# Reordering the first loads and the end of the attention stage in a three-block transformer kernel on one core

## The diff under test

Front: the constants tile is laid out anew, so that the identity matrix (128 columns) comes alone with the first loads, and all other constants come as one load (1,183 columns, 591.5 KB) on ScalarE's queue behind the rows; before, 287 columns came first and the other 1,024 (512 KB) among SyncE's loads. On ScalarE's queue the rows now come ahead of the low-rank weights (`w_lr`). TensorE waits for the constants ahead of the sum of squares, turns chunk 2 of the modulation after chunk 3, ScalarE rounds `w_lr` after taking the four chunks, and VectorE makes its low part ahead of the norm instead of behind it.

End of attention: the first spare product of the last half head stands ahead of the norm sum. ScalarE takes both later spare products, makes the last inverse norm and the tanh of `s_z` ahead of its eight tanh of the convolved tiles, which come last; VectorE copies the last head's output ahead of the last convolution, norms it (`a_out`, which waits for that inverse) ahead of its eight `s_xbc` steps, and multiplies `s_z` right behind them.

```diff
--- before.py
+++ after.py
@@ -82,8 +82,8 @@
 SLOT = 2048
 
 
-C_ID, C_ONE, C_SGN, C_EPS, C_IOTA, C_TRI, C_RANGE, C_SLOT, C_BLK, C_ROT, C_COS, C_SIN, C_FWD, C_BWD, C_END = np.cumsum(
-    [0, 128, 128, 1, 1, 4, 16, 4, 5, 128, 128, 256, 256, 128, 128]).tolist()
+C_ID, C_ONE, C_BLK, C_ROT, C_COS, C_SIN, C_FWD, C_BWD, C_SGN, C_EPS, C_IOTA, C_TRI, C_RANGE, C_SLOT, C_END = np.cumsum(
+    [0, 128, 128, 128, 128, 256, 256, 128, 128, 1, 1, 4, 16, 4, 5]).tolist()
 
 
 def constants():
@@ -475,8 +475,7 @@
                 to = early if r + done < 24 else first if r + done < P else loads
                 to.append((prow[at:at + k, (r + done) // P, :], m[done:done + k, :]))
                 done += k
-        early.append((con[:, 0:C_BLK], A["consts"][:, 0:C_BLK]))
-        loads.append((con[:, C_BLK:C_END], A["consts"][:, C_BLK:C_END]))
+        early.append((con[:, 0:P], A["consts"][:, 0:P]))
         loads.append((w_router[:, :, :], A["router_w"].rearrange(f_rows, p=P)))
         loads.append((router_b[:, :], A["router_bias"].rearrange("(o n) -> o n", o=1).to_broadcast([P, 16])))
         loads.append((w_small[:, 0, :, :], win[:, U_G:U_G + 16].rearrange(f_rows, p=P)))
@@ -726,10 +725,12 @@
             mod_chunk(0, FRONT[0], between=x_turned)
             mod_chunk(0, FRONT[1])
             mod_turn(0)
+            pe.wait_ge(sem("constants"), 16)
             norm_sum([sq[:, k, 0:T] for k in range(KT)], T, each=sem("sq_ready"))
             mod_turn(1)
             mod_chunk(0, FRONT[2])
-            mod_chunk(0, FRONT[3], between=lambda: mod_turn(2))
+            mod_chunk(0, FRONT[3])
+            mod_turn(2)
             mod_turn(3)
 
             h = lambda k: hh[:, k, T:TC]
@@ -1272,12 +1273,12 @@
                     if n + 1 < 2 * A_H:
                         half_linear(hb, TC, 1 - t)
                         marks["s_in", n + 1] = to_act.n
+                    else:
+                        spare.pop(0)()
                     if hd and t == 0:
                         a_values(hd - 1)
                     if hd and t == 1:
                         norm_sum([a_t[:, 0:T]], T)
-                    if n + 1 == 2 * A_H:
-                        spare.pop(0)()
                     a_turned(n)
 
 
@@ -1537,11 +1538,12 @@
             for dst, src in early:
                 act.dma_start(dst, src).then_inc(sem("conditions"), 16)
             act.dma_start(x_in, A["x"][0].rearrange("(t p) n -> p t n", p=P)).then_inc(sem("x_landed"), 16)
+            for dst, src in first:
+                act.dma_start(dst, src).then_inc(sem("first_rows"), 16)
+            act.dma_start(con[:, P:C_END], A["consts"][:, P:C_END]).then_inc(sem("constants"), 16)
+            act.dma_start(w_gate_up[:, :], A["gla_w_gate_up"][0]).then_inc(sem("gate_up_w"), 16)
             act.dma_start(w_lr[:, :, :], gin[:, 3072:3088].rearrange(f_rows, p=P), allow_slow_non_contiguous=True)\
                 .then_inc(sem("low_rank_w"), 16)
-            for dst, src in first:
-                act.dma_start(dst, src).then_inc(sem("first_rows"), 16)
-            act.dma_start(w_gate_up[:, :], A["gla_w_gate_up"][0]).then_inc(sem("gate_up_w"), 16)
 
             act.wait_ge(sem("dve_tile_taken"), 1)
             a(act.activation(cond_t[:, :], cols[:, 0:24], ACT.Tanh, scale=0.5), sem("cond_tanh"))
@@ -1557,12 +1559,12 @@
 
             take_mod()
             squares(lambda k: sq[:, k, 0:T], lambda k: (sem("dve_tile_taken"), marks["x_turned", k // 2]))
-            act.wait_ge(sem("low_rank_w"), 16)
-            act.activation(low_rank_parts[:, 0], w_lr[:, :, :], ACT.Identity).then_inc(sem("low_rank_high"), 1)
             take_mod()
             inverse(D)
             take_mod()
             take_mod()
+            act.wait_ge(sem("low_rank_w"), 16)
+            act.activation(low_rank_parts[:, 0], w_lr[:, :, :], ACT.Identity).then_inc(sem("low_rank_high"), 1)
             round_in(gla_h, mods[:, 0, 0:8])
             in_high_halves(0)
             take(g_lr[0:16, :], parts=16)
@@ -1851,22 +1853,21 @@
                         a_exps(n + 1)
                     if n + 1 < 2 * A_H:
                         take(s_pad[:, n + 1, :, 1:257], src=halves)
+                    else:
+                        spare.pop(0)()
                     if hd and t == 1:
                         inverse(P, load=False)
-                    if n + 1 == 2 * A_H:
-                        spare.pop(0)()
                     take(a_pt[:, hd % 2, :, t * P:(t + 1) * P], lambda ps: ps.rearrange("p (s t) -> p s t", s=4))
 
 
+            spare.pop(0)()
+            spare.pop(0)()
+            inverse(P)
+            a(act.activation(s_zt, s_z, ACT.Tanh, scale=0.5), sem("s_ztanh"))
             for j in range(8):
                 act.wait_ge(sem("s_conv"), j + 1)
                 a(act.activation(s_pad[:, j, :, 0:T], s_x[:, j, :].rearrange("p (s t) -> p s t", s=2), ACT.Tanh,
                                  scale=0.5), sem("s_tanh"))
-                if j == 6:
-                    spare.pop(0)()
-            a(act.activation(s_zt, s_z, ACT.Tanh, scale=0.5), sem("s_ztanh"))
-            spare.pop(0)()
-            inverse(P)
             for t in range(4):
                 take(s_xt[:, t, :], n=512)
             marks["s_xt"] = tiles.n
@@ -2043,9 +2044,9 @@
                                                   in1=x[:, k, :], op0=mul, op1=add))
 
 
-            norm(gains[:, 0, :])
             dve.wait_ge(sem("low_rank_high"), 1)
             tt(low_rank_parts[:, 1], w_lr[:, :, :], low_rank_parts[:, 0].bitcast(F32), sub, done=sem("low_rank_parts"))
+            norm(gains[:, 0, :])
             for i in FRONT[2:]:
                 take_mod(0, i)
                 dve.sem_inc(sem("first_shift"), 1)
@@ -2676,20 +2677,19 @@
                         a_out()
                     if n:
                         s_conv(n - 1)
+            a_attended(A_H - 1)
             s_conv(7)
+            a_out()
 
 
             for j in range(8):
                 dve.wait_ge(sem("s_tanh"), j + 1)
                 xs = s_x[:, j, :].rearrange("p (s t) -> p s t", s=2)
                 stt(xs, s_pad[:, j, :, 0:T], 1.0, xs, add, mul, done=sem("s_xbc"))
-                if j == 6:
-                    a_attended(A_H - 1)
+            dve.wait_ge(sem("s_ztanh"), 1)
+            stt(s_z, s_zt, 1.0, s_z, add, mul)
             ts(col_n, col_c[:, :, 64:P], -1.0, None, mul)
             ts(misc[:, 56:60], d_skip[:, :], 0.5, None, mul)
-            dve.wait_ge(sem("s_ztanh"), 1)
-            stt(s_z, s_zt, 1.0, s_z, add, mul)
-            a_out()
 
             def s_least(hd):
```

## The computation

```python
# front of block 1
cond = jax.nn.silu(c)
sh1, sc1, g1, sh2, sc2, g2 = jnp.split(cond @ ada_w[i] + ada_b[i], 6, axis=-1)
h = modulate(rmsnorm(x, norm_mix_g[i]), sh1, sc1)
...   # gla_mixer: proj = h @ w_in; a_lr @ w_gate_up
# block 3, end of the attention and start of the SSD
p = jax.nn.softmax(s, axis=-1)
return jnp.einsum('bhqk,bhkv->bhqv', p[:, :, 0] - lam * p[:, :, 1], vv)
...
o = rmsnorm_2(o.transpose(0, 2, 1, 3), subln_g) * (1.0 - lam_init)
...
xbc = jax.nn.silu(dwconv(xbc_pre, conv_w, conv_b)).astype(jnp.float32)
...
y = (y + d_skip[:, None] * xs) * jax.nn.silu(z)
...
g_m, g_a, g_s = jnp.split(jax.nn.sigmoid(gate_pre), N_BRANCH, axis=-1)
```

## The kernel as it stood

| what | value |
|---|---|
| median of 3 runs | 1841.29 us (1840.86 to 1841.86) |
| the profiled execution, its span | 1840.86 us, 1839.1 us |
| TensorE matmul / VectorE / ScalarE busy | 96% / 61% / 40% |
| mean granted TensorE clock | 0.984 of full |
| 1430 to 1440 us: TensorE busy | 9.39 of 10.0 us |
| 1440 to 1455 us: TensorE busy | 15.00 of 15.0 us |
| 1458.8 to 1478 us: TensorE, VectorE busy | 19.20, 17.57 of 19.2 us |

### Its profile

The page is one execution under the profiler, slowest core; times in us unless marked ns, Lnnn a source line. Parts: engine busy times, 40 slices in busy tenths (PEclk is TensorE's granted clock), DMA queues, the critical chain, the costliest instruction groups (busy, mean ns, idle before and its releaser), DMA issues.

```text
span 1839.1 us, 23862 instructions
## 1 busy us (share of the span) xinstructions
PE 1757.2 (96%) x9637; PEld 1395.3 (76%) x9637; DVE 1120.2 (61%) x1626; ACT 738.3 (40%) x967; POOL 0.2 (0%) x4
## 2 busy tenths in 40 slices
PE   5899999999998989999999998999999999999999
PEld 3796777777777857777767776996754877889998
DVE  3663554446886353744447886726865664549887
ACT  3432433335665233333344666333323433034443
POOL 0000000000000000000000000000000000000000
PEclk9999899999999999999999999999999999999999
DMA  9957577767886777677786891334551332445550
GB/s 332 292 184 265 202 275 279 282 276 259 328 311 222 229 256 247 229 276 283 281 322 238 338 349 41 91 116 159 186 181 46 100 107 92 138 167 182 184 178 24
DMA packets 179029, 392.98 MB, mean 214 GB/s; under 512 B 11365, under 2 KB 102232, under 8 KB 162536
## 3 DMA queue, kind: packets, MB, share of 16 engines
q1 hardware_dynamic: 177246, 390.10, 59.7%
q10 hardware_dynamic: 1674, 1.36, 0.2%
HBM read 390.39 MB, written 1.05 MB: 213 GB/s over the span
## 4 chain that ended last, share of the span: by engine, by line
PE 85%; DVE 6%; DMA 4%; ACT 3%; issue 1%; ACTq 0%; SPq 0%; DVEq 0%
PE bank L920 19%; PE bank L948 9%; PE bank L567 9%; PE bank L1359 7%; PE bank L1157 5%; PE bank L745 5%; PE bank L1370 3%; PE bank L932 3%; PE bank L594 3%; PE bank L611 2%; PE bank L703 2%; PE bank L627 2%; PE bank L963 2%; DMA ring<-in_gla_w_in_dram 2%; DMA ring<-in_ada_w_dram 1%; PE bank L1315 1%
## 5 line engine op out<-in xcount | busy, mean ns | idle before, releaser
L2237 DVE TENSOR_TENSOR parts<-ring,parts 128x2048 fp32r<-128x2048 f32 x144 | 329.1, 2291 | 168.3 <-ACT parts L1639 167.3
L920 PE MATMUL bank<-parts 128*128 128x512 f32 x1536 | 369.7, 400 | 9.6 <-DVE parts L2313 4.0
L1639 ACT ACTIVATE parts<-ring 128x2048 fp32r<-128x2048 f32 x144 | 275.2, 1917 | 227.9 <-PE bank L920 161.6
L920 PEld LDWEIGHTS bank<-parts 128*128 128x128 f32 x1536 | 292.9, 193 | 79.2 <-issue 18.3
L1454 ACT ACTIVATE work<-bank 128x256 f32<-128x256 f32 (+3 forms) x223 | 97.5, 446 | 418.6 <-PE bank L703 68.7
L948 PE MATMUL bank<-parts 128*128 128x512 f32 x768 | 179.4, 391 | 3.7 <-DVE parts L2262 3.7
L948 PEld LDWEIGHTS bank<-parts 128*128 128x128 f32 x768 | 143.4, 188 | 36.7 <-DVE parts L2262 4.1
L567 PE MATMUL bank<-hh,ring 128*128 128x256 f32 x640 | 141.2, 380 | 2.7 <-ACT hh L1501 2.4
L567 PEld LDWEIGHTS bank<-hh,ring 128*128 128x128 f32 x640 | 121.0, 190 | 21.6 <-issue 5.5
L1359 PE MATMUL bank<-parts 128*128 128x256 f32 x1056 | 128.6, 283 | 1.4 <-DVE parts L2784 1.4
L1359 PEld LDWEIGHTS bank<-parts 128*128 128x128 f32 x1056 | 127.6, 192 | 2.2 <-issue 2.2
(11 more groups left out here) (308 smaller groups left out, 2367.5 us busy)
## 6 DMA issues: line engine op xcount, KB each, us to landing
ring<-in_moe_w_gate_dram SPq DMA_DIRECT2D x64, 1024.0 KB, 6.3
ring<-in_moe_w_up_dram SPq DMA_DIRECT2D x64, 1024.0 KB, 7.6
ring<-in_moe_w_down_dram SPq DMA_DIRECT2D x64, 1024.0 KB, 6.4
ring<-in_ada_w_dram SPq DMA_DIRECT2D x48, 1024.0 KB, 7.4
ring<-in_w_in_dram SPq DMA_DIRECT2D x32, 1024.0 KB, 5.9
ring<-in_w_mod_dram SPq DMA_DIRECT2D x24, 1024.0 KB, 7.5
ring<-in_w_up_dram SPq DMA_DIRECT2D x22, 1024.0 KB, 5.1
ring<-in_gla_w_in_dram SPq DMA_DIRECT2D x12, 1024.0 KB, 8.4
```

The lines of the kernel that those rows point to most:

```text
L920: ins = pe.matmul(bank[:, :], xg[:, a_, k, tile * P:(tile + 1) * P], w[b_][:, j, :], start=k == 0 and n == 0, stop=k == KT - 1 and n == 2)
L1639: act.activation(moe_w[:, n % 3, 0, :], ring[:, g % RING, :], ACT.Identity)\
L2237: dve.tensor_tensor(moe_w[:, n % 3, 1, :], ring[:, (MOE_AT[layer] + AT[key]) % RING, :], moe_w[:, n % 3, 0, :].bitcast(F32), sub).then_inc ...
```

## On the chip

Change in run time: +0.64%.

The changed kernel took 1854.14 us (median; 1850.98 to 1858.89), the kernel before beside it 1841.29 us: a ratio of 1.0064, 95% interval 1.0044 to 1.0084. It is slower, by more than the forecast 8 us and above the upper end of the range, 1851.8 us. The ratios in this document are taken over all fast executions of two kernels and so differ a little from the quotient of two medians (1.0070 here). Single executions of the changed kernel spread over 8 us, so the places are read from the traces, each stretch measured from one TensorE instruction to another. The line number of one and the same instruction differs by a few from kernel to kernel.

A forecast was written before the change was run, and what follows sets the result against it. TensorE bounds the end of the attention, the load of weights the front. The late chain adds 9.2 us and the front takes off 1.2: 1841.3 + 9.2 - 1.2 = 1849.3 us, range 1845.8 to 1851.8.

The forecast's parts named there:

- the forecast 8 us: Whole kernel: slower, 1841.3 + 9.2 - 1.2 = 1849.3 us; chance of slower 0.91, same 0.05, faster 0.04.
- the serial chain from that norm sum to the transposes: End of attention: table loads, logarithm, exponential, gate tanh, eight tanh, one VectorE step; 10.5 us, from about 1454 to 1464.9.
- full again right behind: Behind the late transposes: TensorE is full at once, so some 9.2 us of the 9.5 us delay reach the end.
- 0.3 us of bank wait: At the SSD input transposes: about 0.3 us of bank wait falls away, taken off the 9.5 us later start.
- the forecast 1.2 us of the front: Front: filling the DMA dip gains about 2.4 us, moved constants cost about 1.3, norm behind four chunks; 1.2 us off.
- The early spare product: End of attention: put ahead, it fills a wait of about 1 us, so the norm sum is there at about 1454.
- 5 us of earlier rows: Front: TensorE turns the rows up to 5 us earlier than 19.16 us, but the load of weights bounds this stage.

## Review

### Why the prediction was right in direction and chain, and wrong in what follows the wait

**Main cause.** The whole change took 12.9 us more (1854.14 against 1841.29). The stretch at the end of the attention, from the third head's value products to the 64 products behind the first row products, took 12.2 us more (44.96 against 32.73 us), and the end of the attention changed alone made the kernel slower by a ratio of 1.0076 (1.0051 to 1.0100). With that part changed, but ScalarE's eight tanh back ahead of the last inverse norm and VectorE's norm of the last head back behind its eight steps, the same stretch took 32.89 us and the kernel 1.0005 (0.9988 to 1.0022) of the time before. So the order of that chain is the cause: work that nothing in TensorE's next steps needed (the inverse norm, its table loads, the tanh of the gate, the norm of the last head) was put ahead of the eight tanh and eight VectorE steps that the transposes wait for, and it hangs on a norm sum that TensorE makes only at the very end. TensorE then stood idle for 11.2 us, where before those steps had been done 5.6 us ahead of the transposes.

**The chain was foreseen, and sized 0.7 us too short.** The prediction gave the serial chain from that norm sum to the transposes 10.5 us; TensorE's wait was 11.2 us. It let ScalarE's eight tanh set the pace and added one VectorE step, 6.0 us in all. But each tanh takes 0.66 us and each step of VectorE 0.73, so the eight steps end the chain: 5.8 us from the start of the first step to the transposes, and 6.6 us with the first tanh. The prediction's own figures do not quite close either: a norm sum at 1454 us and 10.5 us of chain give 1464.5 us, not the 1464.9 it names, and 1464.9 us is 9.7 us behind 1455.23, not 9.5. The transposes started 10.5 us later.

**The step that failed: what follows the wait.** The prediction had TensorE "full again right behind" the wait, with 0.3 us of bank wait (TensorE waiting for ScalarE to free a PSUM bank) given back, so that 9.2 us would reach the end. But TensorE's granted clock had fallen to half (0.50, 1.2 GHz): the sixteen transposes took 3.68 us, and from their start to the row products it was 5.96 us, where the kernel before needed 4.21 us with a bank wait of 0.52 us among them. These 1.75 us and the 10.5 us by which the transposes started late make the 12.2 us. With TensorE kept busy by extra products in the wait, the granted clock stayed at 1.00, the transposes took 1.97 us, the row products came 3.53 us behind their start, and the stretch was 2.15 us shorter than with the same order and an idle TensorE. So the bank wait does fall away, by 0.7 us (4.21 less 3.53) and not 0.3, and the clock costs 2.4 us in the full change (5.96 less 3.53) and about 2 us between those two runs. This is shown in the stretch; the whole times of the two runs (1855.58 and 1854.86 us) are too scattered to show it. It takes the time out of the range: 1841.3 and 12.2 less the forecast 1.2 us of the front is 1852.3 us, above 1851.8.

**The early spare product.** It was credited with about 1 us, for a short wait that it fills. It does bring the last norm sum forward by that much: that sum starts 25.5 us behind the third head's value products, against 26.4 us before. With the chain's order put back, the gain was used up by a wait of 1.55 us for the last of the eight steps, so on its own it brings nothing here.

**The front.** The prediction said that 5 us of earlier rows would not last, since the weight stream bounds the front, and took off 1.2 us. The first transpose started 5.7 us earlier, the norm 2.3 us later, and the weights that the chain waits for next landed 1.2 us earlier; at 165 us the chain stood 1.12 us ahead with the front changed alone and 2.14 us in the full change, while the traces with the old front lie within 0.5 us of each other there. So the gain is there, at 1 to 2 us, in the first 165 us. Whether it reaches the end can't be read from the times: the front alone gave 1.0003 with an interval of 0.9986 to 1.0019, wider than the term.

**What stays open.** The stretch at the end of the attention less the gain of the front makes 10 to 11 us; the medians differ by 12.9, and the interval of the ratio is 8.1 to 15.5 us. Between 165 us and that stretch the full change lost 4.8 us against the kernel before and the front changed alone 3.1 us, in stages that the diff doesn't touch. In three runs whose program is that of the kernel before up to there, it was 7.6 us lost in one, and 1.1 and 0.6 us gained in the two others. Stretches of lower granted clock lie elsewhere in each execution (in one stretch of 50 us, 1.00 in one and 0.97 in the other). So a shift of this size comes without the front's doing, but both traces with the new front have it, and one trace of each does not tell chance from cause. The forecast range, from 3.5 us below to 2.5 us above its centre, was narrow for such a spread: 26 executions of the kernel before lay between 1836.89 and 1849.34 us, where the three known beforehand lay within 1 us.

On the tables: the Trainium skill, page "ScalarE: Activation LUTs", section "What ACT_TABLE_LOAD costs", gives about 1283 ns for the load and about 1380 ns of drain besides at each switch. The load is 1.28 us in this trace, but the next instruction starts 0.02 us behind it at both switches of the chain (load at 1457.22, logarithm at 1458.52; load at 1459.45, tanh at 1460.75), and each load starts within 0.02 us of the end of the instruction ahead of it (1457.20 and 1459.44). Here the measurement decides: a switch cost 1.3 us of the chain.

### What to carry to other kernels

When an engine's list is reordered, ask for each item what it waits for: an item that hangs on the last product of the bound engine must not stand ahead of items that the bound engine itself waits for, since the whole list behind it then becomes a serial chain. Look at every list, since another engine's may stand behind the same item (here by an estimate from rows, not by a run: ScalarE's tanh made early alone would have won only 2.2 of the 11.2 us). Price such a chain by the slower of the two engines that pass tiles on, and add what TensorE loses behind a wait of 11 us, here about 2 us at half clock. An earlier start in a front that the weight stream bounds was worth 1 to 2 of its 5.7 us here.

### What the runs showed of the hardware that was not expected

- After a wait of 11.2 us the granted clock was 0.50 for the next 3.4 us of work, and sixteen transposes took 3.68 us; after a wait of 1.55 us in the run with the order put back, and after 0.84 us with the extra products, the clock was 1.00 and they took 1.97 us.
- An inverse norm (logarithm, then exponential) without a table load written ahead of it took two loads of 1.28 us once a tanh stood before it:

```profile
1440.81 1.28 ACT L1470 ACT_TABLE_LOAD   x1
...
1442.11 0.47 ACT L1470 ACTIVATE lnt<-bank,con 128x256 f32<-128x256 f32 x1
1442.60 1.28 ACT L1474 ACT_TABLE_LOAD   x1
1443.89 0.42 ACT L1474 ACTIVATE inv<-lnt 128x256 f32<-128x256 f32 x1
```

  (timeline of the kernel after); at the end of the attention, where one load is written ahead, one load served both.
- Executions of one unchanged kernel differed by up to 12.5 us (1836.89 to 1849.34 us).
